# Sampled attention: sigmoids, a product scan along the keys, and weights turned afterwards

### Which function is being tuned?

```python
z = einsum('bqhd,bkhd->bhqk', q, k) * HEAD_DIM ** -0.5 + bias[None, :, None, None]
mask = k_pos[None, :] < q_pos[:, None]
log_not = where(mask, log_sigmoid(-z), 0.0)
shifted = concatenate([log_not[..., 1:], zeros_like(log_not[..., :1])], axis=-1)
tail = cumsum(shifted, axis=3, reverse=True)
A = where(mask, exp(log_sigmoid(z) + tail), 0.0)
y = einsum('bhqk,bkhd->bqhd', A, v)
```

### What does the change do?

The queries stay on the partitions. All sequences' queries are laid out once, the bias becomes one value per partition, ScalarE computes sigmoid(-z) and sigmoid(z) of 1,024 keys straight from PSUM, VectorE runs one product scan backward over the 1,024 keys and multiplies, and TensorE then turns the weights. The new tokens of all sequences are handled the same way, once, and give each scan its last element. The loops over sequences are written out on TensorE, ScalarE and VectorE; SyncE's loop and the order of its loads stay. A scan in the expert phase also runs backward now. The diff, cut to its core:

```diff
--- before.py
+++ after.py
+        q = ph.sb("q", [P, SB, FT, GROUP])
+        bias, minus = ph.sb("bias", [P, 1]), ph.sb("minus", [P, 1])
+        free_new = ph.sb("free_new", [P, SB])
+        row_i, row_f = ph.sb("row_i", [P, 1], I32), ph.sb("row_f", [P, 1])
+        step_i, step_f = ph.sb("step_i", [P, ST], I32), ph.sb("step_f", [P, ST])
+        y_new, y_rows = ph.sb("y_new", [P, FT, SB, TWO]), ph.sb("y_rows", [P, P])
+        free, A = ph.sb("free", [P, 2, PAST + 1]), ph.sb("A", [P, 2, PAST])
+        A_T = ph.sb("A_T", [P, 2, NPAGE, FT * TWO])
+        by_seq = lambda ap: ap.rearrange("p (b c) -> p b c", b=SB)
+        own, other = by_seq(A[:, 1, 0:SB * NS]), by_seq(A[:, 1, SB * NS:2 * SB * NS])
+        restart, free_n = free[:, 1, 0:SB * NS], free[:, 1, SB * NS:2 * SB * NS]
+        a_n = A_T[:, 1, :, :].rearrange("p n c -> p (n c)")
+        a_n_T = free[0:NS, 1, 0:SB * NS].rearrange("p (f b c) -> p f b c", f=FT, b=SB)
+        ps_t, ps_r = ph.ps("ps_t", [P, 2, 512]), ph.ps("ps_r", [P, PAST])
+        ps_a, ps_y, ps_o = ph.ps("ps_a", [P, 2, 512]), ph.ps("ps_y", [P, 512]), ph.ps("ps_o", [P, FT, TWO])
...
-                sp.dma_start(bias[:, :], T["sb_bias"].to_broadcast([P, SH])).then_inc(g["bias_loaded"], 16)
-
-                def load_keys(b, u):
-                    wait_apart(sp, g["turned"], b * NPAGE + NPAGE, g["passed"])
+                sp.wait_ge(g["bias_zeroed"], 1)
+                for h in range(SH):
+                    at = h // 2 * GROUP + h % 2 * ST
+                    sp.dma_start(bias[at:at + ST, :], T["sb_bias"][:, h:h + 1].to_broadcast([ST, 1])).then_inc(g["bias_loaded"], 16)
+
+                def load_keys(b, u, first=False):
+                    wait_apart(sp, g["turned"], b * NPAGE - NPAGE, passed)
                     load_pages(sp, T["cache_k"], k[:, u, :, :], pages_of(sp, table, b), k_loaded[u])
...
+                nc.gpsimd.memset(bias[:, :], 0.0).then_inc(g["bias_zeroed"], 1)
+                nc.gpsimd.iota(row_i[:, :], pattern=[[0, 1]], base=0, channel_multiplier=1).then_inc(g["counted"], 1)
+                nc.gpsimd.iota(step_i[:, :], pattern=[[1, ST]], base=0, channel_multiplier=0).then_inc(g["counted"], 1)
...
+                def score(b, half):
+                    pe.wait_ge(g["kt_kept"], b * NPAGE + (half + 1) * HALF)
+                    if b and half == 0:
+                        pe.wait_ge(g["z_read"], b)
                     for f in range(FT):
-                        last = nc.tensor.matmul(ps_r[half][group(f), :], q_seq[:, u, f, :], kt[:, half, f, :], start=True, stop=True)
-                    last.then_inc(g["rows_done"], 1)
-
-                def turn_scores(b, u, half):
-
-                    if half == 0:
-                        pe.wait_ge(g["a_in_done"], b + 1)
-                    pe.wait_ge(g["z_rows_kept"], 2 * b + half + 1)
-                    for n in range(half * HALF, (half + 1) * HALF):
-                        at = n % HALF * P
-                        last = nc.tensor.matmul(ps_z[:, u, n, :].rearrange("p (f c) -> p f c", f=FT), z_rows[:, half, at:at + P], used_rows,
-                                                start=(n == 0), stop=False, skip_group_check=True)
-                    if half:
-                        last.then_inc(g["z_done"], 1)
-
-                def sums(b, u, r):
-                    pe.wait_ge(g["sp_done"], b + 1)
-                    nc.tensor.matmul(row(ps_z[:, u]), neg_from[:, :], row(sp_[:, u]), start=False, stop=False, skip_group_check=True)
-                    pe.wait_ge(g["suf_done"], b * (NPAGE - 1) + NPAGE - 1 + 2)
-                    nc.tensor.matmul(row(ps_z[:, u]), neg_ones[:, :], row(suf[:, u]), start=False, stop=True,
-                                     skip_group_check=True).then_inc(g["cum_done"], 1)
-
-                def values(b, u, r):
-
-                    pe.wait_ge(v_loaded[u], r * (16 * NPAGE) + 16 * NPAGE)
-                    pe.wait_ge(g["rows_kept"], b + 1)
-                    pe.wait_ge(g["a_done"], b + 3)
+                        last = nc.tensor.matmul(ps_r[group(f), half * 512:(half + 1) * 512], q[:, b, f, :], kt[:, half, f, :], start=True, stop=True)
+                    last.then_inc(g["scored"], 1)
+
+                def turn_weights(b):
+                    pe.wait_ge(g["weighed"], b + 1)
+                    if b:
+                        pe.wait_ge(g["at_kept"], 2 * b)
+                    for half in range(2):
+                        for n in range(HALF):
+                            at = (half * HALF + n) * P
+                            last = nc.tensor.transpose(ps_a[:, half, n * P:(n + 1) * P], A[:, b % 2, at:at + P], ident[:, :])
+                        last.then_inc(g["a_turned"], 1)
...
                 new_scores()
-                turn(0, 0, 0, 0)
-                new_sums()
-                turn(0, 0, 0, 1)
+                turn(0, 0)
+                turn(0, 1)
+                turn_new()
+                score(0, 0)
+                score(0, 1)
+                turn(1, 0)
                 new_values()
-                for half in range(2):
-                    score(0, 0, half)
-                turn_scores(0, 0, 0)
-                turn_scores(0, 0, 1)
-                both(0, 0, 0, first=True)
-
-                with pe.Fori(0, (SB - 2) // 2) as i:
-                    both(i * 2 + 1, 1, i)
-                    both(i * 2 + 2, 0, i + 1)
-                both(SB - 1, 1, SB // 2 - 1, last=True)
-                turn_rows(SB - 1)
+                turn(1, 1)
+                for b in range(SB):
+                    turn_weights(b)
+                    if b + 1 < SB:
+                        score(b + 1, 0)
+                        score(b + 1, 1)
+                    values(b)
+                    if b + 2 < SB:
+                        turn(b + 2, 0)
+                    turn_rows(b)
+                    if b + 2 < SB:
+                        turn(b + 2, 1)
...
+                nc.scalar.preload_act_table(ACT.Sigmoid)
+
+                def odds(free_out, out, z, done):
+
+                    nc.scalar.activation(free_out, z, ACT.Sigmoid, bias=minus[:, 0:1], scale=-1.0)
+                    nc.scalar.activation(out, z, ACT.Sigmoid, bias=bias[:, 0:1]).then_inc(done, 1)
 
                 def keep_keys(b, pages=range(NPAGE)):
                     for n in pages:
+                        act.wait_ge(g["turned"], b * NPAGE + n + 1)
                         half, at = n // HALF, n % HALF * P
+                        if b and n % HALF == 0:
+                            act.wait_ge(g["scored"], 2 * (b - 1) + half + 1)
                         nc.scalar.activation(kt[:, half, :, at:at + P], ps_t[:, n % 2, :].rearrange("p (f s) -> p f s", f=FT),
                                              ACT.Copy).then_inc(g["kt_kept"], 1)
 
+                def weights(b):
+                    act.wait_ge(g["scored"], 2 * b + 2)
+                    if b == 1:
+                        act.wait_ge(g["y_new_done"], 1)
+                    if b >= 2:
+                        act.wait_ge(g["a_turned"], 2 * (b - 1))
+                    odds(free[:, b % 2, 0:PAST], A[:, b % 2, :], ps_r[:, :], g["z_read"])
+
+                act.wait_ge(g["ready"], ALL_READY)
+                act.wait_ge(g["new_scored"], 1)
+                odds(free_n, a_n, ps_a[:, 0, :], g["new_read"])
+                keep_keys(0)
+                weights(0)
+                for b in range(1, SB):
+                    keep_keys(b)
+                    weights(b)
...
+                step(V.memset(q[:, :, :, :], 0.0))
+                for x_ in range(2):
+                    rows = slice(x_ * HD, x_ * HD + HD)
+                    for f in range(FT):
+                        last = V.tensor_copy(q[rows, :, f, x_ * ST:(x_ + 1) * ST], qs[rows, f, :].rearrange("p (b t) -> p b t", b=SB))
+                step(last)
+                assert count[0] == Q_READY
+                dve.wait_ge(g["bias_loaded"], 16 * SH)
+                step(V.tensor_scalar(minus[:, :], bias[:, :], -1.0, None, ALU.mult))
+                assert count[0] == ALL_READY
+                dve.wait_ge(g["counted"], 2)
+                step(V.tensor_scalar(row_i[:, :], row_i[:, :], ST - 1, None, ALU.bitwise_and))
+                V.tensor_copy(row_f[:, :], row_i[:, :])
+                V.tensor_copy(step_f[:, :], step_i[:, :])
+                V.memset(own, 0.0)
+                step(V.memset(restart, 0.0))
+                V.memset(by_seq(restart)[:, :, NS - 1:NS], 1.0)
+                for b in range(SB):
+                    last = V.tensor_scalar(own[:, b, b * ST:(b + 1) * ST], step_f[:, :], row_f[:, 0:1], None, ALU.is_lt)
+                step(last)
+                step(V.tensor_scalar(other, own, -1.0, 1.0, ALU.mult, ALU.add))
+                dve.wait_ge(g["new_read"], 1)
+                V.tensor_tensor(by_seq(a_n), by_seq(a_n), own, ALU.mult)
+                step(V.tensor_tensor(by_seq(free_n), by_seq(free_n), other, ALU.max))
```

(202 more changed lines are left out.)

94 lines of the change are left out of this document (17 added, 77 removed).

### Where does the old version spend its time?

How to read it: one execution, slowest core, us unless ns; L and a number is a source line. 1 busy time by engine, 2 the same in 40 slices (tenths; PEclk the granted TensorE clock), 3 DMA queues, 4 the chain that set the end, 5 groups by cost and what they waited for, 6 DMA issues and landing times. The chain is left out here.

```text
span 1540.5 us, 29326 instructions
## 1 busy us (share of the span) xinstructions
PE 1338.9 (87%) x10641; PEld 769.6 (50%) x10641; DVE 624.0 (41%) x1214; ACT 424.3 (28%) x860; POOL 133.9 (9%) x338
## 2 busy tenths in 40 slices
PE   5899899989999999878777899779971999999945
PEld 2554555445353535335556888734431555555511
DVE  4201537622718081854333565623345222222217
ACT  3101124113727272744331223201120111111113
POOL 0100110000101020200000000040001111011041
PEclk9899999999999999989987999989995999999978
DMA  9202122721010000336663000070102768956874
GB/s 353 92 0 72 33 87 96 272 88 42 1 42 1 25 18 1 124 99 218 227 222 124 17 4 4 3 232 38 41 34 86 283 206 312 338 165 245 286 266 177
DMA packets 92405, 191.69 MB, mean 124 GB/s; under 512 B 18539, under 2 KB 41586, under 8 KB 87059
## 3 DMA queue, kind: packets, MB, share of 16 engines
q1 hardware_dynamic: 78900, 158.09, 30.2%
q0 software_dynamic: 6256, 20.71, 3.9%
q10 hardware_dynamic: 7152, 11.55, 2.4%
HBM read 163.01 MB, written 27.31 MB: 124 GB/s over the span
## 5 line engine op out<-in xcount | busy, mean ns | idle before, releaser
L2737 PE MATMUL ex_ps_g<-all_mT,ex_xt 128*64 128x256 f32 x1344 | 156.0, 385 | 3.4 <-DMA all_mT<-in_exp_wu 2.1
L1710 PE MATMUL at_ps_z<-all_hT,mix_v_g 128*128 128x363 f32 (+1 forms) x384 | 121.7, 476 | 3.8 <-PEq L511 3.8
L2347 PE MATMUL op_ps_o<-all_hT,op_m_t 128*128 128x512 f32 x256 | 115.8, 608 | 7.9 <-POOL op_m_t L2327 7.9
L2737 PEld LDWEIGHTS ex_ps_g<-all_mT,ex_xt 128*64 128x64 f32 x1344 | 94.0, 138 | 52.1 <-DMA all_mT<-in_exp_wu 3.0
L587 PE MATMUL rp_ps<-all_hT,mix_rp_w 128*128 128x384 f32 (+1 forms) x336 | 108.7, 479 | 3.7 <-PEq L1478 3.7
L1859 DVE TENSOR_SCALAR at_zc<-at_ps_z,at_bias 128x512 f32<-128x512 f32 (+3 forms) x96 | 54.5, 613 | 135.0 <-PE at_ps_z L1726 134.2
L1710 PEld LDWEIGHTS at_ps_z<-all_hT,mix_v_g 128*128 128x128 f32 x384 | 73.4, 193 | 50.8 <-issue 10.0
L352 PE MATMUL fr_big<-all_mT,all_hT 128*128 128x256 f32 (+3 forms) x288 | 95.9, 497 | 3.0 <-DVE all_hT L405 3.0
L587 PEld LDWEIGHTS rp_ps<-all_hT,mix_rp_w 128*128 128x128 f32 x336 | 63.4, 193 | 50.2 <-issue 15.3
L2756 PE MATMUL ex_ps_y<-all_hT,ex_hid_T 128*64 128x512 f32 x336 | 80.5, 600 | 2.4 <-issue 1.5
L2347 PEld LDWEIGHTS op_ps_o<-all_hT,op_m_t 128*128 128x128 f32 x256 | 48.6, 194 | 66.1 <-issue 57.8
(11 more groups left out here) (478 smaller groups left out, 2022.8 us busy)
## 6 DMA issues: line engine op xcount, KB each, us to landing
all_mT<-in_exp_wg SPq DMA_DIRECT2D x34, 512.0 KB, 6.1
all_mT<-in_exp_wu SPq DMA_DIRECT2D x34, 512.0 KB, 7.4
all_hT<-in_exp_wd SPq DMA_DIRECT2D x17, 1024.0 KB, 7.1
all_hT<-in_cache_k SPq DMA_DIRECT2D x64, 256.0 KB, 4.1
sa_v<-in_cache_v SPq DMA_DIRECT2D x64, 256.0 KB, 4.0
slot_rows<-ex_y ACTq DMA_DIRECT2D x84, 128.0 KB, 5.7
mix_v_g<-in_w_mod SPq DMA_DIRECT2D x8, 1024.0 KB, 5.0
rp_w_mod<-in_w_mod SPq DMA_DIRECT2D x8, 1024.0 KB, 5.6
```

Source lines behind the costliest of these rows:

```text
L1710: last = nc.tensor.matmul(third(x_, c), w[:, x_, k, :], hT[:, k, lo:hi], start=(k == 0), stop=(k == KT - 1))
L2347: last = nc.tensor.matmul(ps_o[0:m, u, lo:lo + 512], m_t[:, u, k, 0:m], w[:, k, lo:lo + 512], start=(k == 0), stop=(k == KT - 1))
L2737: final = nc.tensor.matmul(ps_g[rows, u, 0:DE], xt[:, k, HALVES[u]], w1[:, u, x_, k, :], start=(k == 0), stop=(k == KT - 1))
```

### How fast was the old version?

| What | before |
|---|---|
| time, median of 3 runs | 1545.07 us (1543.54 to 1549.31) |
| the profiled execution: span | 1540.5 us |
| sampled attention: first load issued by SyncE to the last output of VectorE | 666.57 to 815.53 us |
| granted TensorE clock, 770 to 790 and 790 to 810 us | 0.74 and 0.94 |
| DMA share and rate, 730 to 750 us | 0.71, 233 GB/s |
| PE, DVE, ACT busy, 730 to 750 us | 17.04, 9.10, 8.13 us of 20 |
| SyncE's waits for TensorE's turned keys, whole stage | 6.7 us in 2 waits, the longest 5.9 |
| scans elsewhere in the kernel | 907 ns (6 of mostly 384 columns), 792 ns (304 columns) |

### What did the forecast say?

The prediction took SyncE's instruction queue, not the replaced arithmetic, to pace the sampled attention. Only the stage's end would shorten, by 4.3 us (811.2 instead of 815.5), giving 1540.8 us, range 1534 to 1547.

### What happened to the run time?

The edit hardly moved the run time (-0.47%).

After the change the kernel took 1539.49 us (median of 6 runs, 1535.89 to 1543.56) beside 1546.43 us before (6 runs, 1542.82 to 1549.32): a ratio of 0.9953, with a 95% interval of 0.9934 to 0.9973. That is 6.9 us less, 4 to 10 us by the interval.

The account below looks back on a forecast made before the run.

Parts of the forecast that it names:

- The queue sets the pace: Sampled attention: SyncE's issuing of eight loads (3.9 us) and reading page numbers (about 5 us) paces it, 9.3 us a step.
- The end of the stage, 4.3 us less: End of sampled attention: last weights ready as the last values land, so it ends at about 811.2 us, not 815.5.
- K2 should stay at about 686: Load of the third sequence's keys: issued at about 686 us as before, waiting for sequence 0's turned keys at about 681.
- The costs of the new operations: Sampled attention: scan of 1,024 columns estimated at 2.2 us, 2 ns a column; the expert phase's backward scan costs the same.
- The eight bias loads: Start of sampled attention: they or written-out loops' code delay third sequence's keys 12 us, giving 1553 us; slower had chance 0.09.

### Why was the prediction right, and where a step missed?

**The main cause.** The stage of the sampled attention is paced by SyncE, which reads eight page numbers (4.7 to 5.9 us) and issues eight loads (3.9 us) for each block of keys or values; a block follows the last by 9.3 us in the mean. The change replaced nearly all of the arithmetic beside that queue, so only what lies before its first blocks and behind its last block could shorten the kernel: the stage fell from 149.3 to 143.4 us, 4.2 us of it behind the last load and 1.7 before. When the page-number reads were taken out of both kernels, the same change shortened the stage by 26.6 us and the kernel's median by 21.1. When 22.1 us of VectorE work were added to six middle sequences of the changed kernel, the stage grew by 0.2 us.

**The queue sets the pace: right.** From the first block that waits for a buffer to the end of the last issue, the queue took 116.0 us before and 117.1 after, though TensorE's wait for key pages went from 10.4 to 34.5 us. With the page-number reads left out of the unchanged kernel the stage took 139.3 us, 10.0 less, and out of the changed one 112.8 us, 30.6 less. A step per page number took 0.57 us in the shortest gap, of which the load from the table is a part of 0.27 us (260/267/478 ns, least, median and most):

```profile
L1902 SPq TENSOR_LOAD <-kv_table x128: 260/267/478, 615.0 to 797.6; - x128
```

The Trainium skill, "DMA: Bandwidth & Descriptors", section "Latency and other measured facts", gives such a register load a floor of about 600 ns. The whole step comes near that, but the load alone lies below it here, so the measured 0.27 us stands. The same page of the Trainium skill, section "Issuing engines are not separate DMA queues", calls the sequencer's time for an issue usually small relative to the transfer. Here it is not: by an estimate a block of 2.1 MB would take 6.2 us at the 339 GB/s seen from 700 to 730 us in the changed kernel with the reads left out, its eight issues alone take 3.9 us, and with its page numbers SyncE needs 8.5 us and more.

**The end of the stage, 4.3 us less: right.** Before, the last product waited for softplus, sums and exponential until 8.4 us after the last issue; afterwards it began 4.3 us after it, as the values landed. From the last issue to the end it is 9.1 us instead of 13.3: 4.2 us. It is a narrow gain: weights and values became ready within 0.2 us of each other, and with three more VectorE passes in the last sequence alone (3.75 us) the stage was 3.3 us longer, at 146.7 us.

**"K2 should stay at about 686": wrong.** This is the step that missed. The load of the third sequence's keys was put at the same time as before, since the keys of sequence 0 were thought turned only at about 681 us. They were turned at 676.7, before SyncE had issued the first values and asked: the multiplications with all new tokens took 1.9 us, ScalarE was free for the keys at 671.4, and nothing stopped TensorE any more for the new tokens' sums. SyncE waited for no turned keys at all (6.7 us before), and the block was issued 2.8 us earlier. Of that 1.1 us were lost again in a slightly slower queue (the last two blocks, for instance, took 13.65 us instead of 12.93). So the stage lost 5.9 us where 4.3 were forecast, and the kernel's median 6.9: 1539.49 us, 1.3 below the forecast 1540.8 and well inside its range of 1534 to 1547. That closeness is in part luck, since the forecast was taken from a median before of 1545.07 us, which became 1546.43 with more runs.

That the early start counts was tested from both sides. When the changed kernel was made to turn half of sequence 0 late, the block came 3.7 us later and the stage took 148.3 us, 4.9 more, in the one trace; its timed runs (1541.74 us, a ratio of 0.9962 to the kernel before) cannot be told from the change's own 0.9953. When the unchanged kernel was made to turn sequence 0 early, the block came 4.4 us earlier and the stage still took 150.6 us, 1.3 more, because the next block of keys then waited 9.1 us for sequence 1, which that order also turned 4 us later. The change brings both: sequence 1 was turned 22.9 us into the stage instead of 33.9.

**The costs of the new operations: right.** The scan over 1,025 columns took 2.29 us (2.2 estimated). The estimate used 2 ns a column, where the kernel's other scans come to 2.4 and 2.6 (907 ns for mostly 384 columns, 792 ns for 304); the long scan came to 2.2. The two sigmoids took 1.12 and 1.11 us. The backward scan in the expert phase took 0.79 us, as before. The eight bias loads were the feared way to a slower kernel, by 12 us. They took 2.71 us of issue and moved the first values by about 3 us counted from the stage's start (8.5 us in, 5.6 before). That was not quite free. SyncE was done with the first values at 677.8 us and went on to the page numbers of the third sequence's keys without a wait, though their buffer had been free since 676.7: by an estimate from these two times the block could have gone out 1.1 us earlier. The turned keys stood behind the bias as well, as ScalarE sat idle for 3.3 us until it was there. What fewer bias loads would bring was not run.

**What stays open.** The medians moved by 6.9 us (4 to 10 by the interval) and the traced stages by 5.9, which agrees. But the profiled executions before and after are equally long, mostly because the RWKV stage behind took 198.1 us instead of 193.0 in that one execution, with a granted clock of 0.66 instead of 0.83 in its second 20 us. In the six other traces that stage took 194.5 to 197.5 us, with the clock there between 0.57 and 0.74; the longest stood behind the shortest sampled stage, but 195.5 us behind the longest, of 150.6 us, as well. By kernel it was 193.0 to 195.5 us in three traces with the old attention and 194.5 to 198.1 in five with the new, so the two overlap. Whether a part of the gain is given back there was not settled; if so, it is too little to show in the medians.

### What carries over to other kernels?

Before making a stage's arithmetic lighter, look at the queue that issues its loads: steps of equal length with hardly a wait for an engine point to the queue itself as the limit, even with the DMA engines 29% idle and TensorE 85% busy, as from 730 to 750 us before the change. Then only the work before its first blocks and behind its last pays, and a large rewrite is worth little until the queue is relieved; fewer register reads (page numbers read ahead, or by a second engine) would be the thing to try, which was not done here. And a load released early can help only if the next one is released too: follow the waits for at least two buffers.

### What did the runs show of the hardware?

- A page number costs SyncE 0.57 us in the shortest gap, more than the 0.49 us to issue the 256 KB load that uses it. The load from the table is 0.27 us of it; the rest are register operations and the check of the number's range. None of them stands in a row of the timeline: they are the gaps between the rows of SyncE's queue.
- With the page-number reads left out of the changed kernel the DMA engines reached a share of 0.99 and 347 GB/s. Four blocks of keys then took 4.7 to 5.3 us to issue, against 3.94 or 3.95 for the same four with the reads; that the full engines cause this is not shown.
- A merged row of the queue can hold a wait. The last two blocks there stand in one row of 16.75 us (17.71 in the unchanged kernel without the reads) with no page number read between them. It is not that the issues became slower: SyncE's longest wait for a product with values, 9.2 us there and 10.3 in the other kernel, lies between the two blocks. The last block alone, in the timeline cut to 755 to 764 us, took 3.65 us. The waits of the changed kernel, then of the unchanged one (total us, times, longest):

```profile
758.14 3.65 SPq L1908 DMA_DIRECT2D sa_v<-in_cache_v  x8
```

```profile
SPq L88 <- PE sa_ps_y L2041: 10.8, 3, 9.2
```

```profile
SPq L88 <- PE sa_ps_y L2068: 21.3, 6, 10.3
```

- TensorE's granted clock fell where it had to wait more. From 700 to 730 us it was 1.00 before (26.5 us busy) and 0.78 after (17.4 us busy), that is, part of the time at 1.2 instead of 2.4 GHz, and a turn of 128 columns took 358 ns in the mean instead of 326. The stage did not grow by it while TensorE had key pages to wait for. In the very last product, on the path, it costs: 3.5 us at a granted clock of 0.54 after the change (3.6 us at 0.50 before), against 1.94 us at 1.00 for the same product one sequence earlier.
